# Start of a decoder step: weight loads ahead of the gains, the first quarter of x split in pairs, the last one transposed behind block 0's first chunk

## Chip, core and metric

The kernel runs on one core of a Trainium2 chip. The metric is the device time of one execution in microseconds, the median of a few; lower is better. Engines: PE is TensorE, ACT is ScalarE, DVE is VectorE, POOL is GpSimd, SP is SyncE, which here only issues DMAs.

## What is computed

One layer for 256 prompt tokens and 8 sample tokens (264 columns), model width 2048, all in float32. The change touches only the start of the first half-step:

```python
def _rms_f32(x):
    xf = x.astype(jnp.float32)
    return xf * lax.rsqrt(jnp.mean(xf * xf, axis=-1, keepdims=True) + NORM_EPS)

def rmsnorm(x, g):
    return (_rms_f32(x) * g.astype(jnp.float32)).astype(x.dtype)

def swiglu(h, w_in, w_out):
    a, b = jnp.split(h @ w_in, 2, axis=-1)
    return (jax.nn.silu(a) * b) @ w_out

xp = xp + 0.5 * swiglu(rmsnorm(xp, g_ffn1[l]), w_ffn1_in[l], w_ffn1_out[l])
```

`w_in` is 2048 x 11264 and `w_out` 5632 x 2048. After that come a projection, two kinds of attention, an output projection, a second half-step and a last norm; the change doesn't touch them.

## The kernel before

Every weight matrix is streamed once from HBM in chunks of 512 KB (two tiles of 128 rows by 512 columns) through a ring of four slots. SP loads chunk c into `raw` (it waits until DVE is done with chunk c - 4). ACT rounds it to `wh` (L1023), DVE makes the rest, `wl = raw - wh` (L1446), and PE multiplies: for each of four output tiles and two row tiles the three products `wh*xh`, `wh*xl`, `wl*xh` (L583 to L585), 24 matmuls a chunk. ACT and DVE run three chunks ahead of PE. `xh` and `xl` are the same split of x times the gain vector; the division by the root of the mean square is put on afterwards, at the output.

Before the first chunk, x has to be turned so that the model width lies on partitions. It is loaded in four quarters of 512 columns (`xn`), each turned by 8 PE transposes (L655) into a PSUM group, `g0` for the even quarters and `g1` for the odd ones. ACT copies the even quarters to `x` (L1078), DVE the odd ones (L1541). Then ACT makes `xh` (L1039, four instructions, one for each of the quarter's tiles) and DVE `xl` (L1480, four). The six gain vectors come as small loads on ACT's own DMA queue (L1071, the last one is `g_gla_out`), all counted by one semaphore `gains_in`; PE turns them in one transpose (L647) and DVE copies them (L1535). `xh` needs them. SP waits for `gains_in` before it issues the first weight load, and PE waits for it between the first quarter and the second.

The sum of squares: ACT squares a quarter into `s_buf` (L1083), DVE folds it into `t_buf` (L1471) and adds it to `ssq` (L1473). `s_buf` is one buffer, so the square of the next quarter waits for L1471 of the one before. PE sums `ssq` over partitions in `mean` (L594, L595), which stands in PE's program after the sixth chunk of block 0 (`k == 6`) and waits for all four quarters. The root (L1044) and its reciprocal follow from it; PE needs the root at `k == 8`.

Each engine's order is written out in the program. `rest_of_x(k)` is what ACT and DVE do between the chunks of block 0: after the split of chunk k + 3, ACT makes `xh` of the last quarter (k = 0) and the squares of the last two quarters (k = 1, 2), and DVE adds the squares and makes the last `xl`.

Of the kernel before, what the change touches and what calls it, by code (L numbers as in the profile page):

```python
# [21 lines left out]
F32 = mybir.dt.float32  # L22
# [3 lines left out]
ALU = mybir.AluOpType  # L26
# [222 lines left out]
def layer_step(nc, x_prompt, x_sample, cache_k, cache_v, state, g_ffn1, w1_in, w1_out, g_mix, w_in,  # L249
# [5 lines left out]
    with ExitStack() as ctx:  # L255
# [99 lines left out]
        def sem(name):  # L355
            return ctx.enter_context(nc.semaphore(name))

        def sems(name, n):
            return [sem(f"{name}{i}") for i in range(n)]
# [11 lines left out]
        eps_set, cleared = sem("eps_set"), sem("cleared")  # L371

        x_in, xs_in = sems("x_in", KT // 4), sem("xs_in")
        x_turned, xs_turned, xs_new = sem("x_turned"), sem("xs_turned"), sem("xs_new")
        x_even, x_odd = sem("x_even"), sem("x_odd")
        x_new = sem("x_new")
        xh_new, xl_new = sem("xh_new"), sem("xl_new")
        sq_new, sq_part, ssq_new = sem("sq_new"), sem("sq_part"), sem("ssq_new")
# [57 lines left out]
        def _(sp):  # L436
# [37 lines left out]
            load_x(0)  # L474
            sp.dma_start(xns[:, :], x_sample[:, 0, :].rearrange("b (k c) -> k b c", c=P)).then_inc(xs_in, 16)
            load_x(1)
            sp.wait_ge(gains_in, 16 * 6)
            load_first(0)
            load_x(2)
            load_first(1)  # L480
# [91 lines left out]
        def _(pe):  # L572
# [25 lines left out]
            def final_read(n):  # L598

                pe.wait_ge(att_taken, FO_BLOCKS - 1)  # L600

            def ffn_in(nth, c0):
                def body(i, first):
                    for k in range(FI_BODY):
                        j, up = k % (FI_BODY // 2), k // (FI_BODY // 2)
                        if k == 0 and not first:
                            pe.wait_ge(gate_in, i + FI_BLOCKS * nth)
                        if k == 0 and first:
                            if nth == 0:
                                pe.wait_ge(x_even, 2)  # L610
                        if first and k == 6:
                            if nth == 0:
                                pe.wait_ge(x_odd, 2)
                            else:
                                pe.wait_ge(att_taken, FO_BLOCKS)
                            mean(1 + 2 * nth, mean_full)
                        if k == FI_BODY // 2:
                            if first:
                                pe.wait_ge(root_new, 1 + nth)
                            else:  # L620
                                pe.wait_ge(up_in, i + FI_BLOCKS * nth)
                        if first and not up and j % 2 == 0:
                            pe.wait_ge(xl_new, 8 * nth + j // 2 + 1)
                        multiply(FI_BODY * i + (c0 + k), (c0 + k) % RING,
                                 lambda t: (xh[:, CK_T * j + t, :], xl[:, CK_T * j + t, :]),
                                 lambda n: groups[up][:, n, 0:T], j == 0, j == KT // CK_T - 1,
                                 final_read if k == 0 and first and nth else None)
                body(0, True)
                with pe.Fori(1, FI_BLOCKS) as i:
                    body(i, False)  # L630
# [7 lines left out]


            pe.wait_ge(ident_in, 16)  # L640
            for q in range(KT // 4):
                if q >= 2:
                    pe.wait_ge((x_even, x_odd)[q % 2], 1)
                if q == 1:
                    pe.wait_ge(gains_in, 16 * 6)
                    n_g = 4 * KT + AT_T + DV // P
                    pe.transpose(g1[:, 3, 0:n_g], gain_rows[0:n_g, :], ident[0:n_g, 0:n_g]).then_inc(gains_full, 1)  # L647
                    pe.wait_ge(gains_new, 1)
                    pe.wait_ge(xs_new, 1)
                pe.wait_ge(x_in[q], 16)  # L650
                for n in range(4):
                    f = slice((4 * q + n) * P, (4 * q + n + 1) * P)
                    g = groups[q % 2]
                    for half in range(2):
                        mm = pe.transpose(g[:, n, half * P:(half + 1) * P], xn[:, half, f], ident[:, :])  # L655
                mm.then_inc(x_turned, 1)
                if q == 0:
                    pe.wait_ge(xs_in, 16)
                    pe.transpose(g1[:, 2, 0:P], xns[:, :], ident[:, :]).then_inc(xs_turned, 1)

            ffn_in(0, FI1)
            for k in range(FO_BLOCKS * FO_CH):
# [350 lines left out]
        def _(act):  # L1013
# [11 lines left out]
            def split_at(c):  # L1025
                n = c - MIX
                split(c, c % RING, c // RING + 1, 0 <= n < len(CHUNKS) and CHUNKS[n][0] == "lr")
# [7 lines left out]
            def x_high_only(q, gain, dyn=False):  # L1035
                if dyn:
                    act.sem_inc(misc, 1)
                for n in range(4):
                    a = act.activation(xh[:, bass.ds(4 * q + n, 1), :], x[:, bass.ds(4 * q + n, 1), :], ACT.Copy,  # L1039
                                       scale=gains[:, gain, bass.ds(4 * q + n, 1)])  # L1040
                a.then_inc(xh_new, 1)
# [27 lines left out]
            for g in (g_ffn1[0], g_mix[0], g_ffn2[0], g_final, g_att[0], g_gla[0]):  # L1069
                k = g.shape[0] // P  # L1070
                act.dma_start(gain_rows[n:n + k, :], g.rearrange("(k p) -> k p", p=P)).then_inc(gains_in, 16)  # L1071
                n += k
            act.wait_ge(gains_new, 1)
            act.wait_ge(eps_set, 1)

            def copy_x(q):
                act.wait_ge(x_turned, q + 1)
                act.activation(x[:, 4 * q:4 * q + 4, 0:TP], groups[q % 2][:, :, 0:TP], ACT.Copy).then_inc(x_even, 1)  # L1078

            def square(q):  # L1080
                if q:
                    act.wait_ge(sq_part, q)
                act.activation(s_buf[:, :, :], x[:, 4 * q:4 * q + 4, :], ACT.Square).then_inc(sq_new, 1)  # L1083

            copy_x(0)
            act.wait_ge(x_even, 1)
            act.wait_ge(xs_new, 1)
            x_high_only(0, 0)
            split_at(0)
            split_at(1)  # L1090
            copy_x(2)
            act.wait_ge(x_odd, 1)
            x_high_only(1, 0)
            square(0)
            split_at(2)
            act.wait_ge(x_even, 2)
            x_high_only(2, 0)
            square(1)

            def rest_of_x(k):  # L1100

                if k == 0:
                    act.wait_ge(x_odd, 2)
                    x_high_only(3, 0)
                elif k <= 2:
                    square(k + 1)

            ffn_in(0, FI1)
            act.wait_ge(uh_new, FI_BLOCKS)
# [326 lines left out]
        def _(dve):  # L1436
# [11 lines left out]
            def low_at(c):  # L1448
                n = c - MIX
                low(c, c % RING, 0 <= n < len(CHUNKS) and CHUNKS[n][0] == "lr")  # L1450
# [16 lines left out]
            def add_squares(nth):  # L1467
                dve.wait_ge(sq_new, nth + 1)
                if type(nth) is not int or nth:
                    dve.wait_ge(ssq_new, nth)  # L1470
                dve.tensor_tensor(t_buf[:, 0:2, :], s_buf[:, 0:2, :], s_buf[:, 2:4, :], ALU.add).then_inc(sq_part, 1)  # L1471
                dve.wait_ge(sq_part, nth + 1)
                dve.tensor_tensor(ssq[:, :, :], ssq[:, :, :], t_buf[:, 0:2, :], ALU.add).then_inc(ssq_new, 1)  # L1473

            def x_low(nth, q, gain, sums=True):

                dve.wait_ge(xh_new, nth + 1)
                for n in range(4):
                    t = bass.ds(4 * q + n, 1)
                    a = dve.scalar_tensor_tensor(out=xl[:, t, :], in0=x[:, t, :], scalar=gains[:, gain, t],  # L1480
                                                 in1=xh[:, t, :].bitcast(F32), op0=ALU.mult, op1=ALU.subtract)
                a.then_inc(xl_new, 1)
                if sums:
                    add_squares(nth)

            def clear_squares():
                link(dve.memset(ssq[:, :, :], 0.0))
# [41 lines left out]

            dve.memset(eps[:, :], EPS).then_inc(eps_set, 1)  # L1530
            dve.sem_inc(lo_done, RING)
            dve.wait_ge(xs_turned, 1)
            dve.tensor_copy(x[:, :, TP:T], g1[:, 2, 0:P].rearrange("p (k b) -> p k b", b=TS)).then_inc(xs_new, 1)
            dve.wait_ge(gains_full, 1)
            dve.tensor_copy(all_gains[:, :], g1[:, 3, 0:4 * KT + AT_T + DV // P]).then_inc(gains_new, 1)  # L1535
            dve.wait_ge(gains_new, 1)
            clear_squares()

            def copy_x(q):
                dve.wait_ge(x_turned, q + 1)  # L1540
                dve.tensor_copy(x[:, 4 * q:4 * q + 4, 0:TP], groups[q % 2][:, :, 0:TP]).then_inc(x_odd, 1)  # L1541

            copy_x(1)
            x_low(0, 0, 0, sums=False)
            low_at(0)
            low_at(1)
            copy_x(3)
            x_low(1, 1, 0, sums=False)
            add_squares(0)
            low_at(2)  # L1550
            x_low(2, 2, 0, sums=False)

            def rest_of_x(k):

                if k == 0:
                    add_squares(1)
                    dve.wait_ge(x_odd, 2)
                    x_low(3, 3, 0, sums=False)
                elif k <= 2:
                    add_squares(k + 1)  # L1560
                    if k == 2:
                        dve.sem_inc(x_new, 4)

            ffn_in(0, FI1)
# [480 lines left out]
```

## Time and profile before

| | us |
|---|---|
| median of 3 runs | 2093.81 |
| lowest, highest | 2092.36, 2095.74 |
| the profiled execution | 2092.67 |
| its span | 2090.9 |
| PE busy | 2061.0 (99%) |
| DVE busy | 1143.2 (55%) |
| ACT busy | 893.1 (43%) |

The span goes from the first to the last instruction. A busy share of 99% on PE is an average; the start and the mixer in the middle are where it falls short. In the views below a start time is in us from the span's start. "idle before" is the time that the engine stood before a row, with what ended it. The DMA queue q1 is SP's, q10 is ACT's.

### The profile page before, as it was taken

The numbers are of one execution on the slowest core, as the hardware profiler recorded it, in microseconds if no ns is written. First come the engines' busy times: TensorE is split into PE (matmuls) and PEld (weight loads), VectorE is DVE, ScalarE is ACT, GpSimd is POOL, SyncE is SP. The second block draws the span as 40 slices with busy tenths as digits, with TensorE's granted clock in tenths as the row PEclk, the third lists the DMA queues.
The fourth block names the chain that finished last, engine by engine and source line by source line (L and its number), as shares of the span: only waits on it lengthen the run. The fifth ranks groups of instructions, "written<-read, shape, count | busy, mean of one in ns | idle before, by whom it ended". The sixth has DMA issues, their size and how long they took to land.

```text
span 2090.9 us, 40440 instructions
## 1 busy us (share of the span) xinstructions
PE 2061.0 (99%) x16619; PEld 2037.6 (97%) x16619; DVE 1143.2 (55%) x1238; ACT 893.1 (43%) x1050; POOL 148.5 (7%) x181
## 2 busy tenths in 40 slices
PE   8999999999999999999999999999999999999998
PEld 7999999999999999999988899999999999999998
DVE  6555555555444444664678747655555555544443
ACT  6443433344343334444456634443344443433433
POOL 0000000000000001000154760000000000000000
PEclk9999999999999999999999999999999999999999
DMA  6655566666555555447997565566666555565553
GB/s 205 187 179 179 169 189 182 180 181 180 178 179 173 187 182 157 149 128 258 306 296 218 168 195 169 172 191 182 180 180 180 181 178 174 174 189 180 174 181 123
DMA packets 200859, 387.53 MB, mean 185 GB/s; under 512 B 14523, under 2 KB 23429, under 8 KB 200757
## 3 DMA queue, kind: packets, MB, share of 16 engines
q1 hardware_dynamic: 193856, 377.27, 58.9%
q10 hardware_dynamic: 6244, 7.05, 1.0%
q8 instruction: 77, 1.26, 0.2%
q0 software_dynamic: 656, 1.74, 0.2%
q14 instruction: 26, 0.21, 0.0%
HBM read 376.91 MB, written 9.11 MB: 185 GB/s over the span
## 4 chain that ended last, share of the span: by engine, by line
PE 90%; DVE 3%; POOL 2%; ACT 2%; DMA 1%; issue 1%; ACTq 0%; SPq 0%; POOLq 0%; DVEq 0%
PE g L583 29%; PE g L584 29%; PE g L585 28%; POOL stream L1980 1%; DVE wl L1446 1%; POOL stream L1987 1%; ACT wh L1023 1%; PE g L786 0%; DVE dif L1632 0%; DVE am L1655 0%; DMA bcast<-rows_q 0%; DMA xn<-in_x_prompt_dram 0%; PE g L818 0%; POOL stream L1968 0%; PE g L800 0%
## 5 line engine op out<-in xcount | busy, mean ns | idle before, releaser
L1446 DVE TENSOR_TENSOR wl<-raw,wh 128x1024 fp32r<-128x1024 f32 x658 | 803.2, 1231 | 777.3 <-ACT wh L1023 777.0
L1023 ACT ACTIVATE wh<-raw 128x1024 fp32r<-128x1024 f32 x658 | 689.6, 1055 | 864.4 <-PE g L585 824.3
L583 PE MATMUL g<-xh,wh 128*128 128x264 f32 x3584 | 1027.3, 287 | 3.5 <-DVE va L1599 1.7
L584 PE MATMUL g<-xl,wh 128*128 128x264 f32 x3584 | 1020.3, 285 | 0.0
L585 PE MATMUL g<-xh,wl 128*128 128x264 f32 x3584 | 1020.1, 285 | 0.0
L583 PEld LDWEIGHTS g<-xh,wh 128*128 128x128 f32 x3584 | 677.6, 189 | 8.5 <-issue 6.7
L584 PEld LDWEIGHTS g<-xl,wh 128*128 128x128 f32 x3584 | 676.3, 189 | 0.3
L585 PEld LDWEIGHTS g<-xh,wl 128*128 128x128 f32 x3584 | 674.7, 188 | 0.0
L583 PE MATMUL g<-uh,wh 128*128 128x264 f32 x1408 | 401.0, 285 | 0.0
L584 PE MATMUL g<-ul,wh 128*128 128x264 f32 x1408 | 400.6, 284 | 0.0
L585 PE MATMUL g<-uh,wl 128*128 128x264 f32 x1408 | 400.5, 284 | 0.0
L585 PEld LDWEIGHTS g<-uh,wl 128*128 128x128 f32 x1408 | 265.2, 188 | 0.0
L584 PEld LDWEIGHTS g<-ul,wh 128*128 128x128 f32 x1408 | 265.1, 188 | 0.0
L583 PEld LDWEIGHTS g<-uh,wh 128*128 128x128 f32 x1408 | 264.8, 188 | 0.0
L1062 ACT ACTIVATE uh<-t_buf 128x1056 f32 (+1 forms) x22 | 23.9, 1088 | 102.2 <-DVE t_buf L1519 102.2
L1968 POOL TENSOR_TENSOR stream<-stream,bcast 128x256 f32<-128x256 f32 x64 | 55.8, 905 | 100.1 <-DMA bcast<-rows_q 100.1
L1939 POOL DMA_DIRECT2D wg<-in_w_gate_dram x1 | 0.5, 513 | 791.1 <-PE g L585 791.1
L1980 POOL TENSOR_TENSOR stream<-stream,pt_s 128x256 f32<-128x256 f32 x64 | 47.6, 778 | 30.4 <-ACT prod L1285 19.9
L1523 DVE TENSOR_TENSOR ul<-t_buf,uh 128x1056 f32 (+1 forms) x22 | 27.7, 1259 | 33.2 <-ACT uh L1062 33.2
L583 PE MATMUL g<-gh,wh 128*128 128x264 f32 x128 | 40.5, 316 | 4.1 <-DVE rg L1599 4.1
L584 PE MATMUL g<-gl,wh 128*128 128x264 f32 x128 | 39.3, 307 | 0.0
L585 PE MATMUL g<-gh,wl 128*128 128x264 f32 x128 | 39.3, 307 | 0.0
(254 smaller groups left out, 1120.1 us busy)
## 6 DMA issues: line engine op xcount, KB each, us to landing
raw<-in_w_ffn_in_dram SPq DMA_DIRECT2D x352, 512.0 KB, 3.8
raw<-in_w_ffn_out_dram SPq DMA_DIRECT2D x176, 512.0 KB, 4.2
raw<-in_w_in_dram SPq DMA_DIRECT2D x96, 512.0 KB, 4.2
raw<-in_w_out_dram SPq DMA_DIRECT2D x32, 512.0 KB, 4.8
stream<-in_state_gla_dram SPq DMA_DIRECT2D x8, 512.0 KB, 7.4
bcast<-rows_v SPq DMA_DIRECT2D x8, 512.0 KB, 7.0
out_dram<-stream ACTq DMA_DIRECT2D x8, 512.0 KB, 6.7
stream<-in_cache_att_k_dram SPq DMA_DIRECT2D x8, 512.0 KB, 7.3
```

What stands on the lines that cost most here:

```text
L583: pe.matmul(out(n), hi, a, start=first and k == 0, stop=False)
L584: pe.matmul(out(n), hi, b, start=False, stop=False)
L585: mm = pe.matmul(out(n), lo, a, start=False, stop=last and k == CK_T - 1)
L1023: act.activation(dst, src, ACT.Copy).then_inc(hi_done, 1)
L1062: act.activation(uh[:, bass.ds(4 * i, 4), :], t_buf[:, :, :], ACT.Copy).then_inc(uh_new, 1)
L1446: dve.tensor_tensor(dst, src, h.bitcast(F32), ALU.subtract).then_inc(lo_done, 1)
L1523: dve.tensor_tensor(ul[:, bass.ds(4 * i, 4), :], t_buf[:, :, :], uh[:, bass.ds(4 * i, 4), :].bitcast(F32), ALU.subtract).then_inc(ul_new, 1)
L1939: pool.dma_start(wg2[0:RANK, :], w_gate2[0]).then_inc(wg2_in, 16)
L1968: a = pool.tensor_tensor(stream[:, slot, cols], stream[:, slot, cols], bcast[:, b % 2, cols], ALU.mult)
L1980: a = pool.tensor_tensor(v[:, hs, :], v[:, hs, :], pt_s[:, t, hs, b:b + 1].to_broadcast([P, 4, HD]), ALU.mult)
L1987: a = pool.tensor_tensor(one, one, two, ALU.add)
```

## The change

- SP no longer waits for `gains_in` before the first weight load, so the order q0, sample, q1, weights 0, q2, weights 1, q3, weights 2, weights 3 is issued without a stop.
- Each quarter has semaphores of its own (`x_turned[q]`, `x_copied[q]`). Quarter 1 goes to the first half of `g1`'s columns and quarter 2 to the second half, one right after the other, without waiting for a copy between; ACT copies quarters 0 and 1, DVE 2 and 3. ACT copies quarter 1 only after quarter 2 is turned.
- Quarter 3 is turned by PE inside block 0, between its first and second chunk, after the copy of quarter 2.
- The `xh` and `xl` of quarter 0 are made in two pairs of tiles, with the split of chunk 0 between the pairs, and PE's first chunk waits only for the first pair.
- ACT does a small activation at the start, before the first copy. DVE clears `ssq` earlier.
- The squares and their sums move one step later: `square(0)` comes after the split of chunk 3, `square(3)` after that of chunk 6, and DVE's `add_squares(3)` after the low part of chunk 7.

```diff
@@ SP
             load_x(1)
-            sp.wait_ge(gains_in, 16 * 6)
             load_first(0)
             load_x(2)
@@ PE
+            def turn_x(q, g, c0):
+                pe.wait_ge(x_in[q], 16)
+                for n in range(4):
+                    f = slice((4 * q + n) * P, (4 * q + n + 1) * P)
+                    for half in range(2):
+                        mm = pe.transpose(g[:, n, c0 + half * P:c0 + (half + 1) * P], xn[:, half, f], ident[:, :])
+                mm.then_inc(x_turned[q], 1)
...
+                        if k == 0 and first and nth == 0:
+                            pe.wait_ge(x_copied[0], 1)
+                            pe.wait_ge(xl_two, 1)
+                        if k == 1 and first and nth == 0:
+                            pe.wait_ge(x_copied[2], 1)
+                            turn_x(3, g1, 0)
+                            pe.wait_ge(xl_new, 1)
...
+            turn_x(0, g0, 0)
+            pe.wait_ge(xs_in, 16)
+            pe.transpose(g1[:, 2, 0:P], xns[:, :], ident[:, :]).then_inc(xs_turned, 1)
+            pe.wait_ge(gains_in, 16 * 6)
+            n_g = 4 * KT + AT_T + DV // P
+            pe.transpose(g1[:, 3, 0:n_g], gain_rows[0:n_g, :], ident[0:n_g, 0:n_g]).then_inc(gains_full, 1)
+            pe.wait_ge(xs_new, 1)
+            pe.wait_ge(gains_new, 1)
+            turn_x(1, g1, 0)
+            turn_x(2, g1, TP)
@@ ACT
+            copy_x(0, g0, 0)
+            act.wait_ge(x_copied[0], 1)
             act.wait_ge(xs_new, 1)
+            act.wait_ge(gains_new, 1)
+            for pair, done in ((0, xh_two), (1, xh_new)):
+                for n in (2 * pair, 2 * pair + 1):
+                    a = act.activation(xh[:, n, :], x[:, n, :], ACT.Copy, scale=gains[:, 0, n:n + 1])
+                a.then_inc(done, 1)
+                split_at(pair)
+            act.wait_ge(x_turned[2], 1)
+            copy_x(1, g1, 0)
+            act.wait_ge(x_copied[1], 1)
             x_high_only(1, 0)
-            square(0)
             split_at(2)
-            act.wait_ge(x_even, 2)
+            act.wait_ge(x_copied[2], 1)
             x_high_only(2, 0)
-            square(1)
             def rest_of_x(k):
-                if k == 0:
-                    act.wait_ge(x_odd, 2)
+                if k == 1:
+                    act.wait_ge(x_copied[3], 1)
                     x_high_only(3, 0)
-                elif k <= 2:
-                    square(k + 1)
+                if k <= 3:
+                    square(k)
@@ DVE
+            for pair, ready, done in ((0, xh_two, xl_two), (1, xh_new, xl_new)):
+                dve.wait_ge(ready, 1)
...
+                low_at(pair)
+            dve.wait_ge(x_copied[1], 1)
+            copy_x(2, g1, TP)
             x_low(1, 1, 0, sums=False)
-            add_squares(0)
             low_at(2)
             x_low(2, 2, 0, sums=False)
             def rest_of_x(k):
                 if k == 0:
-                    add_squares(1)
-                    dve.wait_ge(x_odd, 2)
+                    copy_x(3, g1, 0)
+                elif k == 1:
+                    add_squares(0)
+                    dve.wait_ge(x_copied[3], 1)
                     x_low(3, 3, 0, sums=False)
-                elif k <= 2:
-                    add_squares(k + 1)
-                    if k == 2:
+                elif k <= 4:
+                    add_squares(k - 1)
+                    if k == 4:
                         dve.sem_inc(x_new, 4)
```

## Rows read from the trace of the kernel before

**Rows 1.** The page, part 1: busy us, share of the span, instructions.
```profile
PE 2061.0 (99%) x16619; PEld 2037.6 (97%) x16619; DVE 1143.2 (55%) x1238; ACT 893.1 (43%) x1050; POOL 148.5 (7%) x181
```

**Rows 2.** Windows: stretch, its length, each engine's busy time and instructions, PEclk, DMA share, GB/s.
```profile
7.00:8.00 1.00, 0.60 (x2) 0.18 (x1) 0.53 (x2) 0.89 (x1) 0.00 (x0) 1.00 0.00 0
13.20:17.50 4.30, 3.49 (x16) 3.15 (x17) 2.09 (x2) 3.02 (x5) 0.00 (x0) 1.00 1.06 402
17.50:22.00 4.50, 4.50 (x23) 4.50 (x22) 4.04 (x7) 4.50 (x9) 0.00 (x0) 1.00 0.62 227
...
62.00:120.00 58.00, 58.00 (x479) 58.00 (x478) 30.74 (x26) 23.78 (x23) 0.00 (x0) 1.00 0.57 173
```

**Rows 3.** Waits in the first 62 us: us in total, times, longest.
```profile
PE g L655 <- DMA xn<-in_x_prompt_dram: 9.1, 3, 5.1
...
SPq L443 <- DMA gain_rows<-in_g_gla_out_dram: 4.6, 1, 4.6
```

**Rows 4.** Timeline of SP: start us, us, what.
```profile
1.99 0.58 SPq L469 DMA_DIRECT2D xn<-in_x_prompt_dram  x1
7.27 0.37 SPq L443 DMA_DIRECT2D raw<-in_w_ffn_in_dram  x1
```

**Rows 5.** Timeline of PE.
```profile
7.30 0.39 PE L647 MATMUL g<-ident,gain_rows 74*128 74x74 f32 x1
8.02 1.97 PE L655 MATMUL g<-ident,xn 128*128 128x128 f32 x8 [0.33 <-DVE all_gains L1535]
13.27 1.94 PE L655 MATMUL g<-ident,xn 128*128 128x128 f32 x8 [3.29 <-DMA xn<-in_x_prompt_dram]
...
17.54 0.57 PE L583 MATMUL g<-xh,wh 128*128 128x264 f32 x1
...
37.03 0.61 PE L594 MATMUL g<-ssq,ones 128*128 128x264 f32 x2
```

**Rows 6.** Timeline of ACT.
```profile
3.79 0.24 ACTq L1071 DMA_DIRECT2D gain_rows<-in_g_gla_out_dram  x1
7.11 1.28 ACT L1078 ACT_TABLE_LOAD   x1 [7.11 <-PE g L655]
8.40 1.02 ACT L1078 ACTIVATE x<-g 128x1024 f32<-128x1024 f32 x1
9.46 1.73 ACT L1039 ACTIVATE xh<-x,all_gains 128x264 fp32r<-128x264 f32 x4
...
14.48 1.06 ACT L1023 ACTIVATE wh<-raw 128x1024 fp32r<-128x1024 f32 x1 [2.24 <-DMA raw<-in_w_ffn_in_dram]
...
30.79 1.09 ACT L1083 ACTIVATE s_buf<-x 128x1056 f32<-128x1056 f32 x1 [2.08 <-DVE t_buf L1471]
```

**Rows 7.** Timeline of DVE.
```profile
17.93 1.23 DVE L1541 COPY x<-g 128x1024 f32<-128x1024 f32 x1 [1.13 <-PE g L655]
...
23.18 1.70 DVE L1480 SCALAR_TENSOR_TENSOR xl<-x,all_gains,xh 128x264 fp32r<-128x264 f32 x4
24.80 1.22 DVE L1446 TENSOR_TENSOR wl<-raw,wh 128x1024 fp32r<-128x1024 f32 x1
25.93 0.70 DVE L1471 TENSOR_TENSOR t_buf<-s_buf 128x528 f32<-128x528 f32 x1
...
27.30 1.70 DVE L1480 SCALAR_TENSOR_TENSOR xl<-x,all_gains,xh 128x264 fp32r<-128x264 f32 x4
```

**Rows 8.** DMA issues of the whole span: count, KB each, median us to landing.
```profile
out_dram<-van ACTq DMA_DIRECT2D x4, 256.0 KB, 7.2
...
out_dram<-yn ACTq DMA_DIRECT2D x2, 256.0 KB, 3.8
```

**Rows 9.** Timeline of PE in the mixer.
```profile
1186.53 0.56 PE L583 MATMUL g<-gh,wh 128*128 128x264 f32 x1 [4.05 <-DVE rg L1599]
```

**Rows 10.** Windows of the mixer, columns as in rows 2.
```profile
1186.50:1192.70 6.20, 6.17 (x29) 6.20 (x29) 3.64 (x5) 2.56 (x6) 5.30 (x6) 0.51 0.01 3
987.90:991.30 3.40, 3.40 (x18) 3.40 (x17) 1.23 (x1) 2.65 (x5) 0.00 (x0) 0.51 0.93 297
```

More of the change, by code:

```diff
@@ L373, in layer_step @@
         x_in, xs_in = sems("x_in", KT // 4), sem("xs_in")
-        x_turned, xs_turned, xs_new = sem("x_turned"), sem("xs_turned"), sem("xs_new")
-        x_even, x_odd = sem("x_even"), sem("x_odd")
+        x_turned, xs_turned, xs_new = sems("x_turned", KT // 4), sem("xs_turned"), sem("xs_new")
+        x_copied = sems("x_copied", KT // 4)
+        xh_two, xl_two = sem("xh_two"), sem("xl_two")
         x_new = sem("x_new")
@@ L607, in body @@
                             pe.wait_ge(gate_in, i + FI_BLOCKS * nth)
-                        if k == 0 and first:
-                            if nth == 0:
-                                pe.wait_ge(x_even, 2)
+                        if k == 0 and first and nth == 0:
[5 more added lines that the diff above has]
+                            pe.wait_ge(xl_new, 1)
                         if first and k == 6:
                             if nth == 0:
-                                pe.wait_ge(x_odd, 2)
+                                pe.wait_ge(x_copied[3], 1)
                             else:
@@ L621, in body @@
                                 pe.wait_ge(up_in, i + FI_BLOCKS * nth)
-                        if first and not up and j % 2 == 0:
+                        if first and not up and j % 2 == 0 and (nth or j):
                             pe.wait_ge(xl_new, 8 * nth + j // 2 + 1)
@@ L640, in _ @@
             pe.wait_ge(ident_in, 16)
[L641 to L659, printed above, removed]
+            turn_x(0, g0, 0)
[8 more added lines that the diff above has]
+            turn_x(2, g1, TP)
             ffn_in(0, FI1)
@@ L1072, in _, with copy_x @@
                 n += k
-            act.wait_ge(gains_new, 1)
             act.wait_ge(eps_set, 1)
-            def copy_x(q):
-                act.wait_ge(x_turned, q + 1)
-                act.activation(x[:, 4 * q:4 * q + 4, 0:TP], groups[q % 2][:, :, 0:TP], ACT.Copy).then_inc(x_even, 1)
+            act.activation(tiny[:, 0:1], eps[:, 0:1], ACT.Copy)
+            def copy_x(q, g, c0):
+                act.wait_ge(x_turned[q], 1)
+                act.activation(x[:, 4 * q:4 * q + 4, 0:TP], g[:, :, c0:c0 + TP], ACT.Copy).then_inc(x_copied[q], 1)
             def square(q):
@@ L1083, in square @@
                 act.activation(s_buf[:, :, :], x[:, 4 * q:4 * q + 4, :], ACT.Square).then_inc(sq_new, 1)
-            copy_x(0)
-            act.wait_ge(x_even, 1)
+            copy_x(0, g0, 0)
+            act.wait_ge(x_copied[0], 1)
             act.wait_ge(xs_new, 1)
[L1088 to L1092, printed above, removed]
+            act.wait_ge(gains_new, 1)
[7 more added lines that the diff above has]
+            act.wait_ge(x_copied[1], 1)
             x_high_only(1, 0)
-            square(0)
             split_at(2)
-            act.wait_ge(x_even, 2)
+            act.wait_ge(x_copied[2], 1)
             x_high_only(2, 0)
-            square(1)
             def rest_of_x(k):
-                if k == 0:
-                    act.wait_ge(x_odd, 2)
+                if k == 1:
+                    act.wait_ge(x_copied[3], 1)
                     x_high_only(3, 0)
-                elif k <= 2:
-                    square(k + 1)
+                if k <= 3:
+                    square(k)
             ffn_in(0, FI1)
@@ L1531, in _ @@
             dve.sem_inc(lo_done, RING)
+            clear_squares()
             dve.wait_ge(xs_turned, 1)
@@ L1536, in _, with copy_x @@
             dve.wait_ge(gains_new, 1)
[L1537 to L1547, printed above, removed]
+            def copy_x(q, g, c0):
+                dve.wait_ge(x_turned[q], 1)
+                dve.tensor_copy(x[:, 4 * q:4 * q + 4, 0:TP], g[:, :, c0:c0 + TP]).then_inc(x_copied[q], 1)
+            for pair, ready, done in ((0, xh_two, xl_two), (1, xh_new, xl_new)):
+                dve.wait_ge(ready, 1)
+                for n in (2 * pair, 2 * pair + 1):
+                    a = dve.scalar_tensor_tensor(out=xl[:, n, :], in0=x[:, n, :], scalar=gains[:, 0, n:n + 1],
+                                                 in1=xh[:, n, :].bitcast(F32), op0=ALU.mult, op1=ALU.subtract)
+                a.then_inc(done, 1)
+                low_at(pair)
+            dve.wait_ge(x_copied[1], 1)
+            copy_x(2, g1, TP)
             x_low(1, 1, 0, sums=False)
-            add_squares(0)
             low_at(2)
```

## Prediction

> **What bounds the kernel now.** I read the page's busy shares first: PE is busy for 2061.0 of 2090.9 us [rows 1], so nothing off PE pays unless PE waits for it. The change touches only the start, so next came the windows of the first 62 us with PE's waits. PE stands idle there almost only for the quarters of x, 9.1 us in three waits [rows 3]; the first, 5.1 us, is for quarter 0 and stays. The other two follow from the queue: SP held back everything behind quarter 1 for 4.6 us, until the last gain had landed [rows 3], so the first weights were issued at 7.27 us [rows 4] and the DMA engines moved nothing in 7 to 8 us [rows 2]. Then the timelines: the gains are turned at 7.30, quarter 2 at 13.27 after 3.29 us of waiting, and chunk 0 starts at 17.54, right behind quarter 3 [rows 5]. Its first matmuls run at the lower clock: 23 in 4.5 us against 479 in 58 us later [rows 2], 0.20 against 0.121 us each. From there PE is unbroken to the mean of squares at 37.03 [rows 5]. Behind the mean nothing in PE's order changes. So **the whole effect is: when does the mean's first matmul start, against 37.03, and at which clock does PE go on.**
>
> **What can be won at the front.** The transfers go back to back at 402 GB/s [rows 2], 524 KB each, so 1.3 us apart. Quarter 1 is issued at 1.99 as before [rows 4]; it had landed when PE took it at 8.02 without waiting for it [rows 5], and nothing moved from 7.00 on, so I put its landing at 7.1. Weights 0, quarter 2 and weights 1 follow at 8.4, 9.7 and 11.0, where before PE had quarter 2 at 13.27 and ACT weights 1 at 14.48 [rows 5, 6]: about 3.5 us sooner. The table load (1.28 us, from 7.11 [rows 6]) moves under the wait for quarter 0, so ACT's first copy ends 1.3 us sooner. The pairs let chunk 0 start after two `xh` instead of four, worth 0.9 us (half of 1.73 [rows 6]) while they are on the path. Quarter 3's transposes leave the front (1.94 us [rows 5]) and come back behind chunk 0: 1.94 us at the lower clock and, halved, 1.0 us at the upper; I take 1.5. By itself PE could then start chunk 0 at 9.8 (quarter 2) + 1.95 = 11.8 and reach the mean after 6 chunks of 24 x 0.121 = 2.91, that is 17.5, plus 1.5, plus about 1 us of lower clock: 31.8, which is 5.2 us sooner.
>
> **Who is late next: the squares.** The mean waits for four sums, and these now hang on a long chain through DVE and ACT. Call X the end of the four `xh` of quarter 1. Then DVE runs without a gap: three quarters of `xl`, 1.62 each (23.18 to 24.80); four chunks' low parts (2 to 5), 1.13 each (24.80 to 25.93); the copy of quarter 3, 1.2; `add_squares(0)`, 1.37 (25.93 to 27.30); and the first half of the next one, 0.70 [all rows 7]. That is 4.86 + 4.52 + 1.2 + 1.37 + 0.70 = 12.65. There starts an alternation, because `s_buf` is one buffer: ACT squares (1.0) and only then splits the next chunk (1.06) [rows 6], DVE makes that chunk's low part (1.13) and only then folds the squares (0.70) [rows 7], with handoffs 3.95 a round. Squares 2 and 3 take two rounds, 7.9, and the last addition 0.7. The sum is X + 21.3. Before, `add_squares(3)` stood before the low part of chunk 6; now it stands behind that of chunk 7, so these parts have come onto the path. All of DVE's and ACT's other instructions in the stretch are counted here; the clear of `ssq` and `gains` copy are ahead of it.
>
> **X, and the gains.** ACT copies quarter 1 only when quarter 2 is turned and the splits of chunks 0 and 1 are issued; from the start of that copy to X it is 1.06 + 1.73 = 2.8 (8.40 to 9.46, then L1039) [rows 6].
> The cheap bound: the gains land at 7.3 as before. Quarter 2 is turned at 11.8, ACT has split chunk 1 at 11.1 + 1.0 = 12.1, X = 14.9, the sums are there at 36.2. The mean moves by -0.8 us only, and PE stands still from 31.8 to 36.2.
> The dear bound: the last gain is issued at 3.79 on ACT's queue [rows 6]. Without the wait SP issues about one DMA in 0.5 us from 2.6 on, so weights 0, quarter 2 and weights 1 are in its queue by then, and all queues share the DMA engines. What a loaded SP queue costs a DMA of ACT's queue is shown by two groups of the same size: 256 KB to HBM took 7.2 us in the mixer, where weights and caches stream, and 3.8 us at the end, where little else does [rows 8], so 3.4 us more. Three transfers of 1.3 would be 3.9. Before, with quarter 1 alone in the way, the last gain landed 3.5 us after its issue (3.79 to 7.30 [rows 5, 6]). I take 3.9: the gains land at 11.2. PE, whose program has the gains ahead of quarters 1 and 2, starts quarter 1 0.7 us later (7.30 to 8.02 [rows 5]), at 11.9, ends quarter 2 at 11.9 + 1.97 + 1.95 = 15.8; ACT has waited for the same gains, has split chunk 1 by 15.6 and copies at 15.9; X = 18.7, the sums come at 40.0. **The mean moves by +3.0 us.** PE itself would be there at 15.9 + 17.5 + 1.5 + 0.5 = 35.4 (37.2 if the lower clock holds through chunk 0), so it stands still for 3 to 4.5 us.
> The rows are nearer to the dear bound, since SP's queue is as full there as in the mixer; both ends stay in the range.
>
> The Trainium skill, page "DMA: Bandwidth & Descriptors", section "Queues, rings and completion order", says that a DMA engine takes turns between the queues it has work for and finishes a whole packet of one before it goes to the next. By that rule each of the last gain loads would wait for one transfer of SP's, which speaks against this change and gives the dear end; if a turn took all of ACT's small loads at once, the rule would give the cheap one. The trace's 7.2 against 3.8 us agrees that a queue waits its turn, but no row shows how many loads go in one.
>
> **The clock after the stall.** In the mixer PE stood idle for 4.05 us [rows 9], and the 6.2 us of matmuls behind it ran at a granted clock of 0.51, the lower of the two levels [rows 10]: 3.1 us lost. Elsewhere a lower stretch of 3.4 us [rows 10] cost 1.7. A stall of 3 to 4.5 us at the mean is of the size of the first. Its price is between 0 and 3.1; I take 2.5, since it should nearly always fall. The old slow start (about 19 matmuls, 2 us) is no gain now: it lies ahead of the stall.
>
> **Sum.** Against the profiled execution's own 2092.67 (span 2090.9 and 1.8 around): +3.0 + 2.5 = +5.5, so 2098.2. The median of the runs stands 1.1 above that execution, so 2099.3 in its terms.
>
> **Rivals.**
> 1. *The gains are not delayed.* Turns are short, or the loads are ahead of the weights. For it: they are tiny, and half of them are issued before weights 0. Against: one semaphore counts all six, the last goes last. Mean -0.8, clock +2.5: 2093.81 + 1.7 = 2095.5; if the clock holds too, 2093.0.
> 2. *The gains are late but the clock holds*: +3.0, 2096.8. Against it speaks the row of 4.05 us.
> 3. *The other side: the front's gain comes through.* If the chain of squares were shorter than I make it and the gains in time, PE would bind at the mean: 31.8 against 37.03, 5.2 us faster, 2088.6. It decides where the sums are there before 31.8, X + 21.3 < 31.8, so X below 10.5; weights 1 land at 11 alone, so it takes an error of over 4 us in the chain. Half of it would be -2.
> 4. *The change doesn't do what it says*: the order of issues is SP's own and no other wait stands there, so the transfers do go out early. Hardly possible.
>
> **How the numbers follow.** About 0.2% (4.2 us) is what a measurement of this kernel tells from no change. Forecast (late gains, lower clock) 0.52, spread +3.5 to +7, of which four fifths are over 4.2; late gains with the clock held 0.13; rival 1 0.25, mostly +1.7, never over 4.2; rival 3 0.06 with a gain over 4.2, 0.02 with less; something costlier, such as gains behind all the weights issued early, 0.02. Slower 0.42 + 0.03 = 0.45, faster 0.07, same 0.48. The range 2093.2 to 2101.0 leaves out rival 3 and the far upper end; the forecast's own is 2097.3 to 2100.8.
>
> **What would show it.** Weights 0 issued near 2.6, and quarter 2 landed near 10. The transpose of the gains on PE near 11.2 (forecast) or 7.3 (rival 1). Chunk 0 from 15.9 or from 11.8. ACT's copy of quarter 1 right behind quarter 2's transposes. DVE without a gap up to `add_squares(1)`, then two rounds of some 4 us. On PE an idle stretch ahead of L594 of 3 to 5 us, its end at 40.0 or 36.2, and a granted clock near 0.5 some time after it. I am wrong if the mean starts without an idle time before it, or if the clock stays up behind a stall of that length.

## The result: slower, by 4.4 us, and the profile after

| | before | changed |
|---|---|---|
| median, us (9 runs each) | 2092.36 | 2097.3 |
| lowest, highest | 2090.51, 2095.74 | 2093.61, 2101.31 |
| ratio, 95% interval | | 1.0021 (1.0012 to 1.003) |
| the profiled execution, its span | 2092.67, 2090.9 | 2093.61, 2091.8 |
| the mean's first matmul starts | 37.03 | 38.79 |
| ACT splits chunk 10 (PE has done chunk 6) | 41.12 | 45.16 |

The changed kernel is slower by 0.21%, some 4.4 us (by the interval, 2.5 to 6.3); 5.5 were forecast against the profiled execution.

ACT's split of chunk 10 is the mark used throughout: in both kernels it waits for PE's chunk 6, the first behind the mean, so it tells how far PE has come. Before, then changed:
```profile
41.12 1.06 ACT L1023 ACTIVATE wh<-raw 128x1024 fp32r<-128x1024 f32 x1 [2.77 <-PE g L585]
```
```profile
45.16 1.06 ACT L1026 ACTIVATE wh<-raw 128x1024 fp32r<-128x1024 f32 x1 [7.20 <-PE g L585]
```

The timeline of PE in the changed kernel (start us, us, what; L607 are the transposes of x, L655 the sample's, L658 the gains'):
```profile
5.00 1.94 PE L607 MATMUL g<-ident,xn 128*128 128x128 f32 x8 [5.00 <-DMA xn<-in_x_prompt_dram]
6.73 0.42 PE L655 MATMUL g<-ident,xns 128*128 128x128 f32 x1
10.19 0.39 PE L658 MATMUL g<-ident,gain_rows 74*128 74x74 f32 x1 [3.04 <-DMA gain_rows<-in_g_gla_out_dram]
10.95 3.65 PE L607 MATMUL g<-ident,xn 128*128 128x128 f32 x16 [0.37 <-issue]
14.25 0.57 PE L583 MATMUL g<-xh,wh 128*128 128x264 f32 x1
...
18.16 1.04 PE L607 MATMUL g<-ident,xn 128*128 128x128 f32 x8
...
33.52 0.28 PE L585 MATMUL g<-xh,wl 128*128 128x264 f32 x1
38.79 1.22 PE L594 MATMUL g<-ssq,ones 128*128 128x264 f32 x2 [4.99 <-issue]
```
Read it against [rows 5]. The gains are turned at 10.19 and no longer at 7.30, yet chunk 0 starts at 14.25, 3.3 us sooner than 17.54. PE is through with chunk 5 at 33.8 and then stands for 4.99 us in front of the mean. The view puts "issue" there, which says only that it found nothing that ended the wait; DVE's timeline shows what did:
```profile
28.23 1.22 DVE L1451 TENSOR_TENSOR wl<-raw,wh 128x1024 fp32r<-128x1024 f32 x1
29.36 0.70 DVE L1476 TENSOR_TENSOR t_buf<-s_buf 128x528 f32<-128x528 f32 x1
30.09 0.71 DVE L1478 TENSOR_TENSOR ssq<-ssq,t_buf 128x528 f32<-128x528 f32 x1
32.16 1.22 DVE L1451 TENSOR_TENSOR wl<-raw,wh 128x1024 fp32r<-128x1024 f32 x1 [1.36 <-ACT wh L1026]
33.30 0.70 DVE L1476 TENSOR_TENSOR t_buf<-s_buf 128x528 f32<-128x528 f32 x1
34.04 0.71 DVE L1478 TENSOR_TENSOR ssq<-ssq,t_buf 128x528 f32<-128x528 f32 x1
36.10 1.22 DVE L1451 TENSOR_TENSOR wl<-raw,wh 128x1024 fp32r<-128x1024 f32 x1 [1.35 <-ACT wh L1026]
37.24 0.70 DVE L1476 TENSOR_TENSOR t_buf<-s_buf 128x528 f32<-128x528 f32 x1
37.98 0.71 DVE L1478 TENSOR_TENSOR ssq<-ssq,t_buf 128x528 f32<-128x528 f32 x1
```
The last sum ends at 38.69, and the mean starts 0.1 later. The two rounds (29.36 to 33.30 to 37.24) take 3.94 us each, as worked out from [rows 6, 7].

Two windows of the changed kernel, from PE's stop to the mean and behind it (columns as in rows 2):
```profile
33.80:38.79 4.99, 0.00 (x1) 0.03 (x1) 3.57 (x6) 3.92 (x4) 0.00 (x0) 0.79 0.47 115
38.79:43.50 4.71, 4.71 (x17) 4.30 (x18) 2.17 (x2) 0.00 (x0) 0.00 (x0) 0.50 0.80 251
```
The granted clock falls while PE stands (0.50 from about 36.7) and is 0.50 behind it, up to about 43.5. From the mean to chunk 10's split it is 6.37 us, against 4.09 before (37.03 to 41.12): 2.28 lost. So +1.76 for the stall's end and +2.28 for the clock are +4.04 at the start of the kernel.

One caution on the clock column: at PE's very first matmuls it doesn't show the lower rate. [Rows 2] give 1.00 for 17.5 to 22 us, yet the matmuls there stand 0.20 us apart and later 0.121. In the kernel with the sums on POOL, below, the column reads 0.50 for 31.7 to 35.0 us, and 17 matmuls take these 3.30 us, the same 0.19 to 0.20 each.

The two profiled executions differ by 0.9 us only (the changed kernel's is the fastest of its nine), and the medians by 4.9. The missing 3 us are in the mixer. ACT's first decay instruction behind 900 us, in the kernel before and in the changed one (L1199 has become L1204):
```profile
903.37 0.67 ACT L1199 ACTIVATE dif<-dif 128x512 f32<-128x512 f32 x1 [4.32 <-DVE dif L1632]
```
```profile
907.36 0.68 ACT L1204 ACTIVATE dif<-dif 128x512 f32<-128x512 f32 x1 [4.30 <-DVE dif L1642]
```
and the first matmul of the second half-step, again before and after:
```profile
1304.01 0.28 PE L583 MATMUL g<-xh,wh 128*128 128x264 f32 x1
```
```profile
1305.00 0.28 PE L583 MATMUL g<-xh,wh 128*128 128x264 f32 x1
```
The +4.0 us are whole ahead of the mixer (903.37 to 907.36) and +1.0 behind it (1304.01 to 1305.00). The mixer has no edit, but its length differs from one execution to the next: between these two instructions it took 400.6 us before, 397.6 in this one, and 399.8 to 401.9 in eight of the nine experiments. In the ninth, with SP's wait put back, it took 407.3, and there the granted clock was 0.95 over 960 to 1260 us, against 0.97 to 0.98 in all others. One profile's whole time is too coarse here. In the experiments I read chunk 10's split, which lies ahead of all that, and the ratio beside it. The mark holds: at ACT's 31st split, near 100 us (99.82 before, 103.85 changed), every kernel's difference is within 0.04 us of the one at chunk 10.

### The profile page after: what moved, and what is told of

It is laid out like the page before. It is cut to its first block, busy times and chain, and to the rows that moved or that the text cites. A ratio compares the mean times of both kernels' runs of the same rounds, so it can differ in the third digit from the quotient of the medians.

```text
span 2091.8 us, 40442 instructions
## 1 busy us (share of the span) xinstructions
PE 2058.3 (98%) x16619; PEld 2035.2 (97%) x16619; DVE 1143.0 (55%) x1238; ACT 893.2 (43%) x1051; POOL 149.9 (7%) x181
## 3 DMA queue, kind: packets, MB, share of 16 engines
q0 software_dynamic: 656, 1.74, 0.2%
## 4 chain that ended last, share of the span: by engine, by line
PE 90%; DVE 3%; POOL 2%; ACT 2%; issue 1%; DMA 1%; ACTq 0%; SPq 0%; POOLq 0%; DVEq 0%
PE g L583 29%; PE g L584 29%; PE g L585 28%; POOL stream L1990 1%; DVE wl L1451 1%; POOL stream L1997 1%; ACT wh L1026 1%; PE g L789 0%; DVE dif L1642 0%; DVE am L1665 0%; PE g L821 0%; POOL stream L1978 0%; DMA bcast<-rows_q 0%; DMA gain_rows<-in_g_gla_out_dram 0%; PE g L803 0%
## 5 line engine op out<-in xcount | busy, mean ns | idle before, releaser
L584 PE MATMUL g<-ul,wh 128*128 128x264 f32 x1408 | 400.6, 284 | 0.0
```

Source lines behind the costliest of these rows:

```text
L584: pe.matmul(out(n), hi, b, start=False, stop=False)
```

## Experiments

The edits are shortened. Starts and waits are of one profiled execution each; a ratio is against executions of the kernel before taken beside that experiment's, so 0.001 is 2.1 us.

| kernel | gains turned | mean starts (idle before) | chunk 10's split | against 41.12 | ratio, 95% interval |
|---|---|---|---|---|---|
| changed | 10.19 | 38.79 (4.99) | 45.16 | +4.04 | 1.0021 (1.0012 to 1.003) |
| changed, SP waits again | 7.24 | 39.61 (5.47) | 45.65 | +4.53 | 1.0027 (1.0014 to 1.004) |
| changed, squares closer | 10.43 | 34.89 (1.22) | 39.58 | -1.54 | 0.9994 (0.9985 to 1.0003) |
| changed, gains in SP's queue | 6.98 | 37.58 (5.91) | 43.07 | +1.95 | 1.0012 (1.0003 to 1.0022) |
| changed, PE kept busy | 9.04 | 37.73 (1.65) | 41.90 | +0.78 | 1.0013 (1.0004 to 1.0023) |
| both repairs | 6.99 | 33.35 (0.69) | 37.95 | -3.17 | 0.9989 (0.9981 to 0.9998) |
| before, late squares | 7.14 | 40.56 (4.13) | 46.32 | +5.20 | 1.0028 (1.0017 to 1.0038) |
| gains in SP's queue, sums on POOL | 7.11 | 36.78 (1.03) | 40.94 | -0.18 | 1.0003 (0.9995 to 1.0012) |
| before, no wait in SP | 11.16 | 37.22 (0) | 41.30 | +0.18 | 1.0 (0.9992 to 1.0009) |
| gains in SP's queue, another order of sums | 7.10 | 34.14 (1.80) | 38.27 | -2.85 | 0.9995 (0.9986 to 1.0004) |

**The order of the squares, alone, on the kernel before.**
```diff
 ACT preamble:  -square(0)  -square(1)
 ACT rest_of_x: -elif k <= 2: square(k + 1)     +if k <= 3: square(k)
 DVE preamble:  -add_squares(0)
 DVE rest_of_x: -k == 0: add_squares(1)
                -elif k <= 2: add_squares(k + 1) +elif k <= 4: add_squares(k - 1)
```


> The kernel before with one part of the change alone: the squares and their sums in the later order (square k behind the split of chunk k + 3, add_squares(k - 1) behind the low part of chunk k + 3), nothing else. Theory (this part alone makes the stall): PE arrives at the mean at 37.0 as before, but the sums come at 40.7; PE waits 3.7 us, the clock falls in most runs, chunk 10's split starts at 45 (clock held) to 47 against 41.12: 4 to 6 us slower than before, ratio 1.0018 to 1.0028. Rival (the order of the squares is hidden behind PE): no change.

The waits of PE in its first 62 us:
```profile
PE g L655 <- DMA xn<-in_x_prompt_dram: 9.1, 3, 5.0
PE g L594 <- issue: 4.1, 1, 4.1
```
The waits for x are those of [rows 3], and one of 4.1 us in front of the mean is new. The mean started at 40.56 (40.7 expected), the split at 46.32, the ratio 1.0028. This part of the change by itself makes the whole slowdown and more.

**The squares closer together, in the changed kernel.**
```diff
 ACT rest_of_x: -if k <= 3: square(k)
                +if k <= 1: square(k)
                +elif k == 2: square(2); square(3)
 DVE rest_of_x: -elif k <= 4: add_squares(k - 1)
                +elif k == 2: add_squares(1); add_squares(2); add_squares(3)
```


> The changed kernel with the squares 2 and 3 and their sums issued right behind one another after chunk 5's split and low part, not one step apart behind chunks 6 and 7. Theory (the mean waits for the chain of squares): a round becomes 1.9 us, not 3.95, so the sums are there at X + 17.1 = 34.5, PE arrives at 33.8 and waits under 1 us, the clock stays up, and chunk 10's split starts at 38.7, 6.4 us sooner than changed: 2.4 us faster than before (ratio 0.9989), 6.5 us than the changed kernel. Rival (PE waits for something else at the mean, or loses the clock for another reason): mean stays at 38.8 or the lower stretch stays.

The mean came at 34.89 (34.5 expected), the clock stayed up and the 4.4 us are gone. The split was at 39.58, not 38.7, and ACT's row says why:
```profile
39.58 1.06 ACT L1026 ACTIVATE wh<-raw 128x1024 fp32r<-128x1024 f32 x1 [2.50 <-DMA raw<-in_w_ffn_in_dram]
```
ACT waits 2.50 us for chunk 10's weights: their slot comes free with chunk 6's low part, which now stands behind the last sum. A new wait took the old one's place. From mean to split it is 4.69 us; in the last experiment below, where this wait is gone, 4.13. So of the 0.9 us that the split is behind the expected 38.7 the wait makes some 0.5, and the later mean the rest. It reaches PE by the root, which ACT makes behind this split:
```profile
42.49 0.39 PE L583 MATMUL g<-xh,wh 128*128 128x264 f32 x1 [0.35 <-ACT root L1047]
```

**SP's wait put back, all else as changed.**
```diff
             load_x(1)
+            sp.wait_ge(gains_in, 16 * 6)
             load_first(0)
```


> The changed kernel with SP's wait for the gains put back, all else as changed. Theory (the transfers' landings set X, the end of quarter 1's xh, and the mean of squares starts 21.4 us after X, as in the changed kernel's trace: 17.43 and 38.79): gains at 7.3, but weights 0 at 11.2, quarter 2 at 13.1 and weights 1 at 14.5 as in the trace of before, so X = 18.2 and the mean starts at 39.6, 0.8 us later than in the changed kernel; ACT's split of chunk 10 (which waits for PE's chunk 6) starts near 46, against 45.16 changed and 41.12 before. Rival (the late gains are what costs): mean at 36 to 37 and a time near before's.

The mean at 39.61, as expected (39.6); the split 0.35 sooner than I said. In these two executions the early transfers gain 0.8 us at the mean and 0.5 at the split, more than the gains' delay costs. That is not sure in every execution: with SP's queue full the gains were turned at 9.04 to 11.16 (table), a spread larger than this difference, and the two ratios (1.0027 and 1.0021) overlap.

**The same edit alone on the kernel before: SP's wait taken out.**
```diff
             load_x(1)
-            sp.wait_ge(gains_in, 16 * 6)
             load_first(0)
```


> The kernel before with one part of the change alone: SP doesn't wait for the gains, nothing else. Theory: gains at 10.2 (not 7.3), weights 0 at 10, quarter 2 at 11.8, quarter 3 at 14.4; ACT's chain is hardly sooner (X 17.8 against 18.07), quarter 3 is turned at 16.5 instead of 17.9, chunk 0 starts near 16.3 instead of 17.54, the sums are there at 33.7 before PE's arrival, so the mean starts 1.0 to 1.3 us sooner, at 36: ratio 0.9995. Rival (the late gains cost more than the early loads bring): slower than before, mean behind 37.03.

No change: mean 37.22, split 41.30 and a ratio of 1.0. The expected 1 us did not come, and the 0.2 us the other way is too little for the rival. Chunk 0 starts at 18.07 and not at 16.3. PE's timeline:
```profile
11.16 0.39 PE L646 MATMUL g<-ident,gain_rows 74*128 74x74 f32 x1 [4.04 <-DMA gain_rows<-in_g_gla_out_dram]
11.88 4.45 PE L654 MATMUL g<-ident,xn 128*128 128x128 f32 x24 [0.33 <-DVE all_gains L1534]
18.07 0.36 PE L582 MATMUL g<-xh,wh 128*128 128x264 f32 x1 [1.74 <-DVE wl L1445]
24.46 0.36 PE L582 MATMUL g<-xh,wh 128*128 128x264 f32 x1 [0.31 <-DVE wl L1445]
31.32 0.36 PE L582 MATMUL g<-xh,wh 128*128 128x264 f32 x1 [0.80 <-DVE wl L1445]
```
The quarters are turned without a wait between them, but ACT and DVE have all their work still ahead when the gains come at last, and PE now waits for `wl` three times, 2.85 us together. Here early transfers behind late gains only moved the wait from the DMA to DVE.

**The gains early and the weights early.**
```diff
 SP:  after xns:  +dma g_final, g_att[0], g_gla[0] -> gain_rows   (each then_inc(gains_in, 16))
 ACT: -for g in (g_ffn1[0], g_mix[0], g_ffn2[0], g_final, g_att[0], g_gla[0]):
      +for g in (g_ffn1[0], g_mix[0], g_ffn2[0]):
```


> The changed kernel with the last three gain vectors issued by SP, behind the sample and ahead of quarter 1, the first three by ACT as before. Theory: the gains land by about 6.5 instead of 10.15, but quarter 2 (11.6) and weights 1 (13.0) land as in the changed kernel, so X goes from 17.43 to about 16.8 and the mean from 38.79 to 38.1: the late gains cost only 0.7 us, and the stall and the lower clock stay; within 0.1% of the changed kernel. Rival (the late gains are the main loss): mean at 36 or sooner and a time of before.

The gains are turned at 6.98, and the mean starts at 37.58, 1.2 us sooner than changed, where I had said 0.7. The stall and the lower clock stay. The split comes 2.1 us sooner; the rest is the clock, of whose lower stretch more lies in the stall: it fell about 4 us ahead of the mean here (33.5 against 37.58), and 2 us ahead in the changed kernel (36.7 against 38.79). So the late gains cost 1.2 us at the mean and half of the 4.04 at the split, more than I had expected. The order of the squares is the larger part: drawn closer it took 5.6 us off the split (45.16 to 39.58), with the gains as late as ever.

**PE kept busy in the stall.**
```diff
                                 pe.wait_ge(x_copied[3], 1)
+                                for _ in range(36):
+                                    pe.transpose(g1[:, 3, TP:TP + P], xn[:, 0, 0:P], ident[:, :])
```


> The changed kernel with 36 transposes of a piece of x into an unused part of g1 ahead of the mean, so that PE isn't idle while it waits; they compute nothing that is used. Theory: they take 4.7 us at the upper clock and fit in the stall of 5.0, so the mean still starts at 38.8; the clock stays up, and chunk 10's split starts at 42.9, not 45.16: 2.3 us faster than the changed kernel, still 1.8 slower than before. Rival (the lower clock has another cause, or costs nothing): the split stays at 45.2.

```profile
36.00:37.73 1.73, 0.08 (x1) 0.00 (x0) 1.70 (x4) 0.96 (x2) 0.00 (x0) 1.00 0.22 28
37.73:42.00 4.27, 4.27 (x31) 4.14 (x32) 2.22 (x2) 0.10 (x1) 0.00 (x0) 1.00 0.80 245
```
These are windows of that kernel just ahead of and behind the mean: the granted clock is 1.00, where the changed kernel has 0.50 [its windows above]. From mean to split it is 4.17 us and not 6.37. The mean itself was 1.06 sooner: in this execution the gains came 1.15 sooner, at 9.04. By the ratio the kernel gained some 1.7 us on the changed one where 2.3 were expected, and the two intervals overlap, so the clock's price rests on the profiles. The idle stretch costs twice: by the later mean, and by some 2.2 us of lower clock behind it, the larger part.

**Both repairs together.** The edits are those of the squares and of the gains above.

> The changed kernel with both repairs: three gain vectors issued by SP ahead of quarter 1, and squares 2 and 3 with their sums right behind one another. Theory: X = 16.2 as with the gains alone, sums at X + 17.1 = 33.3, PE arrives at 31.7 and waits 1.6 us, the clock mostly stays up. Chunk 10's weights are issued behind chunk 6's low part, which now comes after the sums, so they bind as in the run with the squares alone: split of chunk 10 at 38.0 (against 39.58 there, 41.12 before): 3.1 us faster than before, ratio 0.9985. Rival: the two repairs don't add up, since PE's arrival and not the sums binds: 39.5.

Chunk 0 is early (12.70), the mean starts at 33.35, the split is at 37.95 (38.0 expected), and the ratio is 0.9989 (0.9981 to 0.9998): 2.3 us faster than before, where 3.1 were expected.
```profile
33.35 0.68 PE L599 MATMUL g<-ssq,ones 128*128 128x264 f32 x2 [0.69 <-issue]
37.95 1.06 ACT L1031 ACTIVATE wh<-raw 128x1024 fp32r<-128x1024 f32 x1 [2.40 <-DMA raw<-in_w_ffn_in_dram]
```
PE waits 0.69 us at the mean and not 1.6, for it was there a microsecond later than in the kernel with the gains alone (31.67). There it ran at the upper rate already at quarter 2's transposes (1.10 us for eight), here these took 1.97. This version beats both kernels, by a tenth of a per cent; its gain is about half of the effect that this change had the other way.

**The sums on POOL.**
```diff
 gains in SP's queue as above; ACT's order as changed
 DVE rest_of_x: all add_squares taken out
 POOL, after its first DMA:
+            pool.wait_ge(vec, 1)
+            for n in range(4):
+                pool.wait_ge(sq_new, n + 1)   (and ssq_new, n)
+                pool.tensor_tensor(t_buf[:, 0:2, :], s_buf[:, 0:2, :], s_buf[:, 2:4, :], ALU.add).then_inc(sq_part, 1)
+                pool.wait_ge(sq_part, n + 1)
+                pool.tensor_tensor(ssq[:, :, :], ssq[:, :, :], t_buf[:, 0:2, :], ALU.add).then_inc(ssq_new, 1)
```


> The changed kernel with three gain vectors issued by SP ahead of quarter 1, and with the four sums of squares of the first norm made by POOL, which is idle there, not by DVE; the order of ACT's squares is as changed. Theory: the sums leave DVE's chain; POOL takes 2 to 4 us for a sum (905 ns for 128x256 in the mixer), the last square follows chunk 6's split at about 30, so the sums are there by 33 to 34; PE arrives at 31.7 and waits 1 to 2 us, and chunk 6's weights are ready in time, so chunk 10's split starts at 37 to 38: 3 to 4 us faster than before, ratio about 0.9983. Rival (POOL is slower, or takes DVE's time at the shared memory port): DVE's low parts become longer than 1.22 us and the mean is no sooner than with both repairs.

The rival was right in what it forecast: DVE's instructions are longer, and the mean is later than with both repairs. DVE's and POOL's timelines in that kernel:
```profile
18.79 1.70 DVE L1490 SCALAR_TENSOR_TENSOR xl<-x,all_gains,xh 128x264 fp32r<-128x264 f32 x4
...
24.63 4.11 DVE L1490 SCALAR_TENSOR_TENSOR xl<-x,all_gains,xh 128x264 fp32r<-128x264 f32 x4 [0.73 <-ACT xh L1047]
28.67 10.23 DVE L1456 TENSOR_TENSOR wl<-raw,wh 128x1024 fp32r<-128x1024 f32 x5
```
```profile
22.90 2.19 POOL L1955 TENSOR_TENSOR ssq<-ssq,t_buf 128x528 f32<-128x528 f32 x1
25.59 1.38 POOL L1953 TENSOR_TENSOR t_buf<-s_buf 128x528 f32<-128x528 f32 x1 [0.50 <-ACT s_buf L1091]
```
While POOL adds, the same four `xl` take DVE 4.11 us and not 1.70, and a low part 2.05 (10.23 over 5, the last behind POOL's last addition), not 1.22. An addition takes POOL 1.3 to 2.2 us, where DVE needs 0.70, and the mean is at 36.78, 3.4 us later than with both repairs. PE had already stood for 1.90 us in front of chunk 5, waiting for its low part, and ran at 0.50 behind that. The offload costs DVE more than the additions did. That the two engines meet at a memory port was expected, but no run here tells a port from another cause; what is shown is that DVE's instructions are longer while POOL adds.

**Between the two orders.**
```diff
 ACT: as changed.  DVE rest_of_x (on the kernel with the gains in SP's queue):
+                elif k == 2: add_squares(1); add_squares(2)
+                elif k == 3: add_squares(3)
```


> The changed kernel with three gain vectors issued by SP ahead of quarter 1, and an order of the sums between the two tried: add_squares(1) and (2) behind chunk 5's low part, then chunk 6's low part, then add_squares(3); ACT's order as changed. Theory: chunk 6's low part no longer stands behind the last sum, so chunk 10's weights are issued about 1.5 us sooner and don't bind, while the sums come 0.6 us later, at 33.9, and PE waits about 2 us. Split of chunk 10 at 37.8 against 37.95 with both repairs and 41.12 before, ratio 0.9988. Rival (the shorter stall was what kept the clock up): it falls in some runs, and the time is 1 to 3 us worse than with both repairs.

```profile
38.27 1.06 ACT L1031 ACTIVATE wh<-raw 128x1024 fp32r<-128x1024 f32 x1 [3.46 <-PE g L590]
```
The wait for chunk 10's weights is gone, as expected: the split now waits for PE. But the sums come 0.8 us later, so the mean does too (34.14 against 33.35), and PE waits 1.80 us; the wait that is gone gives back 0.5. The split is 0.3 behind that with both repairs (38.27 against 37.95), the medians are alike (2090.81 and 2090.87), and the intervals overlap. The rival fell: the granted clock was 1.00 from mean to split.

## The prediction, step by step

- **"The whole effect is the mean's start and the clock behind it"**: right. Ahead of the mixer, the kernel is later by what stands at the mean and behind it, 4.04 us.
- **Transfers sooner by 3.5 us**: too much. In the kernel with early gains (three small loads more ahead of it) PE took quarter 2 at 11.15, after a wait for its landing: 2.1 us sooner than the 13.27 of [rows 5]; 9.7 was expected. I had let the stream run from quarter 1 on at the 402 GB/s of [rows 2]; in 5 to 8 us the changed kernel moved 301 GB/s. It didn't enter the sum: in the changed kernel PE took quarter 2 without a wait, and the gains set X.
- **The gains land at 11.2**: PE turned them at 10.19 in the profile, and at 9.04 to 11.16 in the other kernels that load early. Nearer to the dear bound, as taken. That each small load waits for one large one was argued, not shown; the spread over 2 us speaks for something less regular. The Trainium skill, page "DMA: Bandwidth & Descriptors", section "Queues, rings and completion order", says that a DMA engine takes turns between the queues, a whole packet at a time; the delay, 10.19 against 7.30, agrees with the direction of that rule, and no row shows how many loads go in one turn.
- **X + 21.3**: right, term by term (DVE's first half at 30.06, 12.63 behind X; two rounds of 3.94). X was 17.43 (ACT's four `xh` of quarter 1, start 15.69, 1.74 us), the mean at 38.79 is 21.36 behind it. With SP's wait put back it was 18.23 and 39.61, 21.38.
- **Mean +3.0**: +1.76. The term that was off is X, expected at 18.7: 1.0 us of it is the gains' landing, and the last 0.3 comes from the two quarters, whose transposes ran in one stretch of 3.65 us and not 3.9.
- **PE's arrival 35.4**: 33.8, since it started chunk 0 1.6 us sooner, so the stall was longer than the 3 to 4.5 us expected: 4.99.
- **The clock, 2.5 us**: 2.28, and 2.20 by the kernel that keeps PE busy. The other stalls of that size cost less behind them, 1.4 to 1.95 us (last section), so 2.5 was near the top.
- **Rival 1 (gains not delayed)** fell, and would not have saved the time: with the gains early the changed kernel is still at 1.0012, +1.95 us at the split, close to the +1.7 that the rival was priced at. **Rival 2 (the clock holds)** fell. **Rival 3 (the front's gain comes through)** fell, though both repairs together bring 3.2 us of its 5 at chunk 10's split.
- **The sum, +5.5**: +4.04 at chunk 10's split, so 1.46 too high, 1.24 of it in the mean's start, by X, and 0.22 in the clock. By the ratio it was +4.4.
- **The median, 2099.3**: 2097.3. Some of this difference is in the baseline and not in the change: the forecast stood on the 2093.81 of three runs, and nine gave 2092.36.

## What to carry to other kernels

When a start is made quicker, follow the last thing that anyone downstream waits for, here a norm's sum of squares, not the first matmul. Moving side work "one step later" behind a ring's next chunk ties it to the other engine's order: with one buffer between two engines, a round cost 3.9 us, and 1.9 with the squares and sums back to back. And each of the four waits of PE of 4.1 to 5.9 us cost more than its length, for the matmuls behind it ran at half the clock for a while.

## What was not expected of the hardware

I had named longer DVE instructions as a rival, but not their size: beside POOL's float32 additions DVE's `xl` instructions took 2.4 times as long (4.11 against 1.70 us for four). And the granted clock stayed at 1.00 behind idle stretches of 0.69, 1.22 and 1.80 us ahead of the mean, while behind 4.13, 4.99, 5.47 and 5.91 us it was at about half (0.50 to 0.53) each time. A short stretch is no guarantee: in the kernel with the sums on POOL it was 0.50 from 31.7 to 35.0 us, behind an idle stretch of only 1.90. Nor does the price grow with the length. From mean to split it was 5.76 us behind 4.13, 6.37 behind 4.99, 6.04 behind 5.47 and 5.49 behind 5.91, against 4.09 without a stall. In the last three the clock fell inside the idle stretch, so part of the lower stretch lay where PE had nothing to do; behind 4.13 it was still 1.00 when PE went on, fell then, and was back after some 4 us.
